# Two decoder layers with indexed sparse attention: one of the seven row sets of a threshold search is counted on GpSimd

## The chip, the core and the metric

The kernel runs on one core of one Trainium2 chip. The metric is the device time of one execution in microseconds (us); the core has the engines TensorE (PE in the profile), VectorE (DVE), ScalarE (ACT), GpSimd (POOL) and SyncE (SP), which run their own instruction streams and meet at semaphores.

## What is computed

Two layers of a hybrid decoder. Each normalizes, projects once, feeds three mixers (indexed sparse attention, a state-space scan, causal pooling), projects back and ends with a gated feed-forward block. The change lies in the sparse attention, where each query attends only to its best 256 keys by an indexer score. In the reference that is, cut down:

```python
def blk(args):                                   # prompt, 1024 tokens
    sc = indexer_scores(qib, wb, k_idx)
    sc = jnp.where((key_pos[None, :] <= pos[:, None])[None], sc, -jnp.inf)
    _, idx = lax.top_k(sc, topk)                 # topk = 256
    valid = idx <= pos[None, :, None]
    return sparse_attend(qb, _gather_rows(k, idx), _gather_rows(v, idx), valid)
...
# sample, 8 sequences of 4 tokens over 4096 cached keys each: the same with paged keys and values
_, idx = lax.top_k(sc, topk)
```

## The kernel before

**The search.** No sorted list is made. For every query row (128 rows on the 128 partitions) the kernel looks for the 256th largest score, bit by bit. The scores are kept as integer codes that sort as the floats do (`codes(j)`), in seven sets: j = 0 to 5 are the prompt's blocks of 128 queries, with P * (j + 3) keys, so 384, 512, 640, 768, 896 and 1024 columns; j = 6 is the sample, with 1056 columns. The blocks of the first 256 queries need no search. There are PASSES = 32 passes in each layer, 16 over the upper 16 bits (read as int16, every second half-word) and 16 over the lower ones. Each pass compares every set with a candidate (`cand`, a column of `srch` for each set), counts the columns below it, and sets or leaves one bit. Pass i + 1 can't begin before all seven counts of pass i are in.

**Who counts.** `tally` (L2629 to L2642) on VectorE counts sets 6, 0, 1 and 2, each with one instruction that compares and sums (L2635). ScalarE counts the sets of `SIGNED = (3, 4, 5)` with a Sign activation that sums (L1902), widest first. For set 6 the rows' partial counts are summed over partitions by a small TensorE product (`count`, L1345), which waits for VectorE's first instruction of the pass. `counts_in` (L2656 to L2661) takes that sum into the table of counts (L2659), waits for ScalarE's three, and then L2682 compares the counts with their limits and L2684 makes the new candidates; `thr_ready` releases ScalarE for the next pass. Every fourth pass from pass 6 on, VectorE also evicts two banks of logits within the pass (`logits_in`, L2627).

**What runs beside it.** The search shares its passes with the sample's key work. In pass i, after its count, TensorE turns the key tile i - 1 in two halves (`keys`; transposes at L843) and multiplies the halves turned before with the queries (L1370); then it does a piece of the next modulation (L997), for which SP's queue brings 512 KB of weights a pass. ScalarE copies the two turned halves out (L1893) behind its three counts, and only then turns to the next pass.

**GpSimd's queue.** In this stretch it does nothing but issue indirect gathers: `rows_of` (L725) brings the key tile n into one of four buffers once TensorE has released it (`s_kv_used`, incremented by the first L1370 product of a later tile). 32 key tiles, then 32 value tiles, which wait for later stages. It issues them in this order, written out by hand:

```python
passed(pool, l, 6)
for n in range(K_TILES):
    pool.wait_ge(s_kv_used, l * 64 + n + 5)
    rows_of(k_rows, n % 4, n // 16, n // 4 % 4, n % 4)
```

After pass 15 VectorE rewrites the codes for the lower digit (L2696, 6.5 us), and after pass 31 it makes the selection masks (L2726 to L2734).

Of the kernel before, what the change touches and what calls it, by code (L numbers as in the profile page):

```python
# [8 lines left out]
I16, U16 = mybir.dt.int16, mybir.dt.uint16  # L9
# [5 lines left out]
P = 128  # L15
# [33 lines left out]
ROT_DMAS = (2, 4, 4, 4, 4, 4, 4, 4)  # L49


SIGNED = (3, 4, 5)
PASSES = 32
HALF = PASSES // 2
SEL_ORDER = (5, 4, 3, 2, 1, 0, 6)
# [284 lines left out]
def build(nc, a, o):  # L340
    ctx = ExitStack()
    with ctx:
        def sem(name):
            return ctx.enter_context(nc.semaphore(name))
# [31 lines left out]
        def S(off, width, p0=0, n=P):  # L376
            t, _, off = place(off)
            return t[p0:p0 + n, off:off + width]
# [60 lines left out]
        col_in = sem("col_in")  # L439
        y_act, y_dve, s_y = sem("y_act"), sem("y_dve"), sem("s_y")  # L440
        chunk_summed = sem("chunk_summed")
        ada_done, ada_rows, sel_ready, neg_ready = sem("ada_done"), sem("ada_rows"), sem("sel_ready"), sem("neg_ready")
        FENCES = 5
        N_OUT, N_TAIL = 7, 9
# [53 lines left out]
        O_PTT = [[R(14, 1024 * (4 + 2 * t + g)) for g in range(2)] for t in range(2)]  # L498
        O_M1, O_RS = R(21, 800), R(23, 512)
        neg_s = S(O_NEG, 528).bitcast(BF16)  # L500

        block = ctx.enter_context(nc.Block())

# [15 lines left out]
        def passed(eng, l, k, pre=1):  # L519

            eng.wait_ge(fence, (l * FENCES + (FENCE_OF[k] + pre)) * 2)
# [99 lines left out]
        def _(pool):  # L621
# [28 lines left out]
            for l in range(DEPTH):  # L650
# [71 lines left out]
                def rows_of(rows, buffer, gq, oc, j):  # L722
                    b = 4 * gq + j
                    settle(pool)
                    pool.indirect_dma_start(  # L725
                        out=S(O_KV[buffer], 1024), out_offset=None, in_=rows,
                        in_offset=bass.IndirectOffsetOnAxis(ap=page_idx[:, b * OCT + oc:b * OCT + oc + 1], axis=0),
                    ).then_inc(s_kv[buffer], 16)

                passed(pool, l, 6)  # L730
                for n in range(K_TILES):
                    pool.wait_ge(s_kv_used, l * 64 + n + 5)
                    rows_of(k_rows, n % 4, n // 16, n // 4 % 4, n % 4)
                for n in range(K_TILES):
                    if n < 4:
                        pool.wait_ge(neg_ready, l * 7 + 7)
                    elif n < 8:
                        pool.wait_ge(heads_read, l * 8 + MASK_USED[n - 4])
                    elif n < 12:
                        pool.wait_ge(logits_ready, l * 64 + 64)  # L740
                    elif n < 16:
                        pool.wait_ge(heads_done, l * 8 + 8)
                    else:
                        pool.wait_ge(s_kv_used, l * 64 + (8 + K_TILES) + n - 15)
                    rows_of(v_rows, n % 16, n // 16, n // 4 % 4, n % 4)
# [33 lines left out]
        M_X, M_POS, M_NEG, M_EXPA = (O_SMALL + i for i in (12, 48, 84, 120))  # L779
        S_SUM, S_NMX, S_RS = O_SMALL + 84, O_SMALL + 100, O_SMALL + 102  # L780
        M_RAW, M_NEED = O_SMALL + 132, O_SMALL + 140
        O_HIST, O_REJ, O_ABOVE = O_SMALL + 12, R(9), R(9, 128)
        M_MX, M_NMX, M_SUM, M_RS, M_SMX = (O_SMALL + i for i in (148, 156, 12, 28, 36))

        ACR, XDT, BTK = ((R(2), R(2, 512)), (R(8, 512), R(8, 768)), (R(10, 256), R(10, 384)))
# [15 lines left out]
        def score(j):  # L801

            return S(O_SS, TOK) if j == 6 else S(R(10, S_OFF[j + 2]), P * (j + 3))

        def codes(j):

            return S(R(17), TOK) if j == 6 else S(H(0, S_OFF[j + 2]), P * (j + 3))

        def digits(j, i):

            if i >= HALF:
                return codes(j)
            return codes(j).bitcast(I16)[:, 1::2]

        def counted(j, i):

            return S(O_HIST + 7 * (i % HALF) + j, 1)

        def slog(gq, oc):

# [796 lines left out]
        def _(act):  # L1617
# [114 lines left out]
            for l in range(DEPTH):  # L1732
# [162 lines left out]
                for i in range(PASSES):  # L1895
                    if i == HALF:
                        modulation_rows(w_empty, ada_base(l) + 2 * KD)
                        modulation_columns(SEARCH_ROWS[l][0][1])
                    act.wait_ge(thr_ready, l * PASSES + (i + 1))
                    for j in SIGNED[::-1]:  # L1900
                        junk = S(O_JUNK + 1296 + (S_OFF[j + 2] - S_OFF[5]) // 2, P * (j + 3) // 2).bitcast(BF16)
                        act.activation(junk, digits(j, i), ACT.Sign, bias=srch[:, 0, j:j + 1], scale=-1.0,  # L1902
                                       accum_out=counted(j, i)).then_inc(sign_counted, 1)
                    if i:
                        keys_copied(i - 1)
# [191 lines left out]
        def _(dve):  # L2097
# [157 lines left out]
            for l in range(DEPTH):  # L2255
# [373 lines left out]
                def tally(i, sets):  # L2629


                    for j in sets:
                        n = TOK if j == 6 else P * (j + 3)
                        junk = S(O_JUNK + (768 if j == 6 else S_OFF[j + 2] // 2), n // 2).bitcast(BF16)
                        ins = dve.tensor_scalar(junk, digits(j, i), cand[:, j:j + 1], None, ALU.is_lt, ALU.add,  # L2635
                                                accum_out=S(M_RAW, 1) if j == 6 else counted(j, i))
                        if j == 6:
                            ins.then_inc(count_raw, 1)
                            if i > 5 and i % 4 == 2:
                                logits_in((i - 6) // 4)  # L2640
                        else:
                            step.only(ins)  # L2642
# [1 line left out]
                step.only(dve.tensor_copy(cand, C("cand_h", 7)))  # L2644
                step.wait()
                dve.sem_inc(thr_ready, 1)
                tally(0, (0, 1, 2))
                bank = Dr.next()
                read(dve.tensor_tensor(S(O_SS + 1024, NS, 96, 32), B(bank, [[1, NS]], 0, 96, 32), C("causal_s", NS, 0, 96, 32), ALU.add))
                ended(dve, l, 6)  # L2650
# [5 lines left out]
                def counts_in(i):  # L2656

                    dve.wait_ge(count_sum, l * (PASSES + 1) + (i + 1))
                    step.only(dve.tensor_copy(counted(6, i), XB[:, 0:1]))  # L2659
                    dve.wait_ge(sign_counted, l * 3 * PASSES + 3 * (i + 1))  # L2660
                    step.wait()  # L2661

                def above(limit, out):
# [11 lines left out]
                for i in range(PASSES):  # L2675
                    low = i // HALF
                    bit = 32768.0 / 2 ** (i % HALF)
                    tally(i, (6, 0, 1, 2) if i else (6,))
                    if bit > 1:
                        step.only(dve.tensor_scalar(base, cand, -0.5 * bit, None, ALU.add))  # L2680
                    counts_in(i)
                    step(dve.tensor_tensor(hit, S(O_HIST + 7 * (i % HALF), 7), room if low else C("limit", 7), ALU.is_le))  # L2682
                    if bit > 1:
                        step(dve.scalar_tensor_tensor(out=cand, in0=hit, scalar=bit, in1=base, op0=ALU.mult, op1=ALU.add))  # L2684
                        dve.sem_inc(thr_ready, 1)  # L2685
                        continue
                    step(dve.tensor_tensor(cand, cand, hit, ALU.add))
                    if not low:


                        step(dve.scalar_tensor_tensor(out=prefix, in0=cand, scalar=-1.0, in1=C("half", 7), op0=ALU.add, op1=ALU.add))
                        above(many_limits, first)
                        step.only(dve.tensor_tensor(room, first, C("limit", 7), ALU.add))
                        for j in (5, 4, 3, 6, 0, 1, 2):
                            x = codes(j)
                            step.only(dve.scalar_tensor_tensor(out=x, in0=x.bitcast(I16)[:, 1::2], scalar=prefix[:, j:j + 1],  # L2696
                                                               in1=x.bitcast(U16)[:, 0::2], op0=ALU.is_equal, op1=ALU.mult))
                        step(dve.tensor_copy(cand, C("cand_l", 7)))
                        dve.sem_inc(thr_ready, 1)
                    else:  # L2700


                        above(many_rooms, over)
                        step(dve.tensor_tensor(over, over, first, ALU.add))
                        step(dve.tensor_tensor(over, over, C("share", 7), ALU.mult))
                        step(dve.tensor_scalar(need, over, -1.0, float(TOPK), ALU.mult, ALU.add))
                        step(dve.scalar_tensor_tensor(out=base, in0=cand, scalar=-1.0, in1=C("half", 7), op0=ALU.add, op1=ALU.add))
                        hi, lo, tmp = (code[:, k, 0:7] for k in range(3))
                        step.only(dve.tensor_copy(hi, prefix))
                        step(dve.tensor_copy(lo, base))  # L2710
                        step(dve.tensor_scalar(hi, hi, 16, None, ALU.logical_shift_left))
                        step(dve.tensor_tensor(hi, hi, lo, ALU.bitwise_or))
                        step(dve.tensor_scalar(tmp, hi, 31, 0x7fffffff, ALU.arith_shift_right, ALU.bitwise_and))
                        step(dve.tensor_tensor(hi, hi, tmp, ALU.bitwise_xor))
# [295 lines left out]
```

## Time and profile before

| | us |
|---|---|
| median of 3 runs | 3243.0 (3237.93 to 3244.01) |
| profiled execution, span from first to last instruction | 3218.5 |
| the median run less that span | 24.5 |
| search of layer 1, first tally to last decision | 157.2 |
| search of layer 2, the same | 158.2 |

The profile gives for the profiled execution its span alone. The runs above were timed in other executions, and the 24.5 us between their median and the span (19.4 to 25.5 over the three) are taken as what lies around the span. TensorE is busy for 94% of the span, VectorE for 50%, ScalarE for 41% and GpSimd for 8%. In a timeline row the columns are the start (us from the span's start), the duration in us, engine, line, operation, output and input with their shapes, and how many instructions of that kind are merged in the row; in brackets stands how long the engine was idle before it and who released it. Durations of consecutive VectorE and ScalarE instructions overlap by up to 0.1 us, so that the distance of two starts is the better price of one in a row of them.

### The profile page before, as it was taken

How to read it: one execution, taken by the hardware profiler on the slowest of the kernel's cores; microseconds unless marked ns; L12 is line 12 of the kernel's file. 1: busy time of each engine (PE TensorE's matmuls, PEld its weight loads, DVE VectorE, ACT ScalarE, POOL GpSimd, SP SyncE). 2: the span in 40 equal slices, each digit the busy share in tenths (PEclk: the TensorE clock that was granted, in tenths of full speed). 3: DMA queues.
4: the chain of work that ended last, by engine and by line, in shares of the span. 5: the costliest groups of instructions: out<-in, count | busy, mean ns of one | idle time of the engine just before them, and what ended most of it. 6: DMA issues, size and time to landing. Idle time of an engine off the chain costs nothing.

```text
span 3218.5 us, 56238 instructions
## 1 busy us (share of the span) xinstructions
PE 3014.0 (94%) x20185; PEld 2635.5 (82%) x20185; DVE 1604.0 (50%) x3493; ACT 1334.5 (41%) x2398; POOL 262.7 (8%) x334
## 2 busy tenths in 40 slices
PE   7999878889999999999989997889899999999998
PEld 5899433558999999999989963346599999999998
DVE  4565699764722322322556567986474222222234
ACT  4433688665522122122443247866564211211234
POOL 1012321011000000000000141100300000000000
PEclk8999989989999999999999998999899999999999
DMA  6622365026311111111432343620642111111124
GB/s 201 163 65 69 108 236 184 2 100 196 99 52 43 48 46 43 48 46 46 116 89 55 69 131 132 209 92 2 230 129 63 45 46 50 46 42 52 46 72 139
DMA packets 356491, 293.60 MB, mean 91 GB/s; under 512 B 85288, under 2 KB 319206, under 8 KB 356024
## 3 DMA queue, kind: packets, MB, share of 16 engines
q1 hardware_dynamic: 325036, 186.21, 19.8%
q0 software_dynamic: 31152, 104.76, 10.5%
q8 instruction: 112, 1.84, 0.2%
q14 instruction: 83, 0.68, 0.1%
q10 hardware_dynamic: 108, 0.11, 0.0%
HBM read 273.33 MB, written 9.78 MB: 88 GB/s over the span
## 4 chain that ended last, share of the span: by engine, by line
PE 64%; DVE 6%; issue 3%; ACT 2%; DMA 1%; POOL 0%; DVEq 0%; ACTq 0%; POOLq 0%; SPq 0%
PE bank L859 44%; PE bank L876 11%; PE bank L843 2%; DVE arena L2635 2%; PE bank L1436 1%; PE bank L1410 1%; DMA arena<-in_cache_v,page_idx 1%; PE bank L917 1%; ACT arena L1902 1%; DVE w_lo L2107 1%; PE bank L1241 0%; PE bank L1370 0%; PE bank L1499 0%; POOL arena L725 0%; ACT w_hi L1629 0%
## 5 line engine op out<-in xcount | busy, mean ns | idle before, releaser
L859 PE MATMUL bank<-h_hi,w_hi 128*128 128x352 f32 x2736 | 891.7, 326 | 11.7 <-DVE arena L2261 7.2
L859 PE MATMUL bank<-h_lo,w_hi 128*128 128x352 f32 x2736 | 880.0, 322 | 0.0
L859 PE MATMUL bank<-h_hi,w_lo 128*128 128x352 f32 x2736 | 879.2, 321 | 0.0
L2107 DVE TENSOR_TENSOR w_lo<-weights,w_hi 128x1024 fp32r<-128x1024 f32 x250 | 306.4, 1225 | 678.0 <-ACT w_hi L1629 671.5
L859 PEld LDWEIGHTS bank<-h_hi,w_hi 128*128 128x128 f32 x2736 | 515.9, 189 | 17.2 <-issue 13.7
L859 PEld LDWEIGHTS bank<-h_lo,w_hi 128*128 128x128 f32 x2736 | 516.5, 189 | 0.3
L859 PEld LDWEIGHTS bank<-h_hi,w_lo 128*128 128x128 f32 x2736 | 515.2, 188 | 0.0
L1629 ACT ACTIVATE w_hi<-weights 128x1024 fp32r<-128x1024 f32 x250 | 264.1, 1056 | 453.3 <-PE bank L859 294.6
L843 PEld LDWEIGHTS bank<-arena 128*128 128x128 f32 (+2 forms) x1717 | 199.3, 148 | 163.3 <-issue 95.3
L843 PE MATMUL bank<-arena 128*128 128x128 f32 (+2 forms) x1717 | 271.1, 290 | 46.1 <-ACT arena L1939 15.8
L876 PE MATMUL bank<-g_hi,w_hi 128*128 128x352 f32 (+2 forms) x768 | 255.7, 333 | 11.1 <-DVE arena L767 5.4
L876 PE MATMUL bank<-g_lo,w_hi 128*128 128x352 f32 (+2 forms) x768 | 249.3, 325 | 0.0
L876 PE MATMUL bank<-g_hi,w_lo 128*128 128x352 f32 (+2 forms) x768 | 249.0, 324 | 0.0
L2864 DVE SCALAR_TENSOR_TENSOR stream<-bank,arena,stream 128x352 f32<-128x352 f32 (+3 forms) x192 | 109.8, 572 | 259.7 <-PE bank L859 200.4
L2014 ACT ACTIVATE g_hi<-arena 128x352 f32 (+1 forms) x132 | 65.8, 498 | 401.1 <-DVEq L2909 401.1
L2908 DVE TENSOR_TENSOR arena<-arena,bank 128x352 f32<-128x352 f32 x132 | 68.8, 522 | 313.1 <-PE bank L859 311.8
L2635 DVE TENSOR_SCALAR_CACHE_REDUCE arena<-arena,srch 128x384 bf16<-128x384 int16 (+7 forms) x256 | 213.1, 884 | 10.9 <-DVE srch L2684 10.1
L859 PE MATMUL bank<-g_hi,w_hi 128*128 128x352 f32 x672 | 216.9, 323 | 0.0
L859 PE MATMUL bank<-g_lo,w_hi 128*128 128x352 f32 x672 | 215.5, 321 | 0.0
L859 PE MATMUL bank<-g_hi,w_lo 128*128 128x352 f32 x672 | 215.3, 320 | 0.0
L1902 ACT ACTIVATE arena<-arena,srch 128x1024 bf16<-128x1024 int16 (+5 forms) x192 | 197.4, 1032 | 24.3 <-DVEq L2685 14.1
L2009 ACT ACTIVATE arena<-bank 128x352 f32<-128x352 f32 x132 | 61.3, 464 | 320.4 <-PE bank L859 311.0
(396 smaller groups left out, 4369.6 us busy)
## 6 DMA issues: line engine op xcount, KB each, us to landing
arena<-in_w_ada SPq DMA_DIRECT2D x96, 512.0 KB, 4.5
weights<-in_w_down SPq DMA_DIRECT2D x48, 512.0 KB, 3.9
weights<-in_w_gate SPq DMA_DIRECT2D x44, 512.0 KB, 3.8
weights<-in_w_up SPq DMA_DIRECT2D x44, 512.0 KB, 3.8
weights<-in_w_in SPq DMA_DIRECT2D x66, 256.0 KB, 3.8
weights<-in_w_down SPq DMA_DIRECT2D x32, 448.0 KB, 3.6
weights<-in_w_out SPq DMA_DIRECT2D x96, 128.0 KB, 2.9
weights<-in_w_out SPq DMA_DIRECT2D x48, 256.0 KB, 3.1
```

What stands on the lines that cost most here:

```text
L843: return pe.transpose(out, in_, C("ident", n, 0, 0, n))
L859: mm = pe.matmul(bank[:, 0:TC], wt[:, w], xt[:, x], start=(k + m == 0), stop=(k == n_k - 1 and m == 2))
L876: mm = pe.matmul(bank[:, 0:wide], wt[:, w], xt[:, x], start=(k + m == 0), stop=(k == KD - 1 and m == 2))
L917: mm = pe.matmul(banks[u][2][:, 0:TC], wt[:, w], xt[:, x], start=(k + m == 0), stop=(k == KD - 1 and m == 2))
L1629: act.activation(w_hi[:, w], S(O_W + n % 2 * UNIT, UNIT), ACT.Copy).then_inc(unit_hi, 1)
L1902: act.activation(junk, digits(j, i), ACT.Sign, bias=srch[:, 0, j:j + 1], scale=-1.0, accum_out=counted(j, i)).then_inc(sign_counted, 1)
L2009: A.done(act.activation(S(R(16, c * TC), TC), bank[:, 0:TC], ACT.Silu), wait=True)
L2014: act.activation(g_hi[:, bass.ds(slot * TOK + c * TC, TC)], S(R(17, c * TC), TC), ACT.Copy).then_inc(tile_hi, 1)
L2107: dve.tensor_tensor(w_lo[:, w], S(O_W + n % 2 * UNIT, UNIT), w_hi[:, w].bitcast(F32), ALU.subtract).then_inc(unit_lo, 1)
L2635: ins = dve.tensor_scalar(junk, digits(j, i), cand[:, j:j + 1], None, ALU.is_lt, ALU.add, accum_out=S(M_RAW, 1) if j == 6 else counted(j, i))
L2864: ins = dve.scalar_tensor_tensor(out=x, in0=bank[:, 0:w], scalar=S(O_MOD + 9 * (gate + j), 1), in1=x, op0=ALU.mult, op1=ALU.add)
L2908: read(dve.tensor_tensor(S(R(17, c * TC), TC), S(R(16, c * TC), TC), bank[:, 0:TC], ALU.mult))
```

## The change

Set 1 (512 columns) moves from VectorE to GpSimd, set 3 (768) from ScalarE to VectorE, and set 0 (384) from VectorE to ScalarE. On GpSimd comparing and summing are separate: it writes marks (1 where the code is below the candidate, as bf16), adds the upper half to the lower three times (256, 128, 64 columns), each step behind a semaphore wait on the one before, and leaves 64 partial sums, which VectorE adds up with a `tensor_reduce` in `counts_in`, behind one more wait. GpSimd's counts are put between its gathers: `pool_count(0)` ahead of the fence, `pool_count(n - 2)` ahead of the wait and the issue of key tile n.

```diff
-SIGNED = (3, 4, 5)
+SIGNED = (0, 4, 5)
+POOLED = 1
+DVE_SETS = (2, 3)
...
+                def pool_count(i):
+
+                    pool.wait_ge(thr_ready, l * PASSES + (i + 1))
+                    pool.tensor_scalar(junk(POOLED), digits(POOLED, i), srch[:, 0, POOLED:POOLED + 1], None, ALU.is_lt).then_inc(pool_marked, 1)
+                    x = junk(POOLED)
+                    for k, w in enumerate((256, 128, 64)):
+                        pool.wait_ge(pool_marked, 3 * (l * PASSES + i) + k + 1)
+                        pool.tensor_tensor(x[:, 0:w], x[:, 0:w], x[:, w:2 * w], ALU.add).then_inc(pool_marked if w > 64 else pool_counted, 1)
+
+                pool_count(0)
                 passed(pool, l, 6)
                 for n in range(K_TILES):
+                    if n > 2:
+                        pool_count(n - 2)
                     pool.wait_ge(s_kv_used, l * 64 + n + 5)
                     rows_of(k_rows, n % 4, n // 16, n // 4 % 4, n % 4)
+                for i in range(K_TILES - 2, PASSES):
+                    pool_count(i)
...
-                tally(0, (0, 1, 2))
+                tally(0, DVE_SETS)
...
                     dve.wait_ge(sign_counted, l * 3 * PASSES + 3 * (i + 1))
+                    dve.wait_ge(pool_counted, l * PASSES + (i + 1))
+                    step.only(dve.tensor_reduce(counted(POOLED, i), junk(POOLED)[:, 0:64], AX.X, ALU.add))
                     step.wait()
...
-                    tally(i, (6, 0, 1, 2) if i else (6,))
+                    tally(i, (6, *DVE_SETS) if i else (6,))
```

The rest of the diff moves the helpers `codes`, `digits` and `counted` up so that GpSimd's block can use them, and makes `junk(j)`, where the compared columns are written, one function for all three engines. The tables of limits follow `SIGNED` by themselves.

## Rows read from the trace of the kernel before

**Rows 1.** Page, part 4: the chain that ended last, share of the span by engine.

```profile
PE 64%; DVE 6%; issue 3%; ACT 2%; DMA 1%; POOL 0%; DVEq 0%; ACTq 0%; POOLq 0%; SPq 0%
```

**Rows 2.** Search of layer 1: busy PE, PEld, DVE, ACT, POOL; clock, DMA share, GB/s.

```profile
396.88:554.04 157.16, 126.27 (x704) 52.68 (x705) 139.80 (x412) 134.60 (x262) 31.05 (x32) 0.92 0.63 215
```

**Rows 3.** Timeline of VectorE, layer 1: starts of passes 6 to 10, pass 7 in detail.

```profile
430.78 1.31 DVE L2635 TENSOR_SCALAR_CACHE_REDUCE arena<-arena,srch 128x1056 bf16<-128x1056 int16 x1 [0.17 <-DVE srch L2684]
...
436.01 1.31 DVE L2635 TENSOR_SCALAR_CACHE_REDUCE arena<-arena,srch 128x1056 bf16<-128x1056 int16 x1 [0.17 <-DVE srch L2684]
...
437.25 0.61 DVE L2635 TENSOR_SCALAR_CACHE_REDUCE arena<-arena,srch 128x384 bf16<-128x384 int16 x1
...
437.78 0.74 DVE L2635 TENSOR_SCALAR_CACHE_REDUCE arena<-arena,srch 128x512 bf16<-128x512 int16 x1
...
438.45 0.87 DVE L2635 TENSOR_SCALAR_CACHE_REDUCE arena<-arena,srch 128x640 bf16<-128x640 int16 x1
...
439.25 0.17 DVE L2680 TENSOR_SCALAR srch<-srch 128x7 f32<-128x7 f32 x1
439.32 0.15 DVE L2659 COPY arena<-bank 128x1 f32<-128x1 f32 x1
439.50 0.17 DVE L2682 TENSOR_TENSOR srch<-arena 128x7 f32<-128x7 f32 x1
...
440.04 1.31 DVE L2635 TENSOR_SCALAR_CACHE_REDUCE arena<-arena,srch 128x1056 bf16<-128x1056 int16 x1 [0.17 <-DVE srch L2684]
...
443.65 0.17 DVE L2682 TENSOR_TENSOR srch<-arena 128x7 f32<-128x7 f32 x1
...
444.18 1.31 DVE L2635 TENSOR_SCALAR_CACHE_REDUCE arena<-arena,srch 128x1056 bf16<-128x1056 int16 x1 [0.17 <-DVE srch L2684]
...
448.22 1.31 DVE L2635 TENSOR_SCALAR_CACHE_REDUCE arena<-arena,srch 128x1056 bf16<-128x1056 int16 x1 [0.17 <-DVE srch L2684]
```

**Rows 4.** Timeline of ScalarE, layer 1: pass 8.

```profile
440.35 1.14 ACT L1902 ACTIVATE arena<-arena,srch 128x1024 bf16<-128x1024 int16 x1
...
441.49 1.03 ACT L1902 ACTIVATE arena<-arena,srch 128x896 bf16<-128x896 int16 x1
...
442.51 0.92 ACT L1902 ACTIVATE arena<-arena,srch 128x768 bf16<-128x768 int16 x1
...
443.43 1.06 ACT L1893 ACTIVATE arena<-bank 128x512 f32<-128x512 f32 x2
```

**Rows 5.** Timeline of TensorE, layer 1: pass 8 and the count of pass 9.

```profile
441.41 0.38 PE L1345 MATMUL bank<-arena 128*128 128x1 f32 x2 [0.18 <-DVE arena L2635]
...
442.22 1.05 PE L1370 MATMUL bank<-arena 128*32 128x512 f32 x2
...
445.56 0.38 PE L1345 MATMUL bank<-arena 128*128 128x1 f32 x2 [0.29 <-DVE arena L2635]
```

**Rows 6.** Timeline of GpSimd, layer 1: a gather behind another, and one in pass 8.

```profile
407.32 0.94 POOL L725 DMA_INDIRECT arena<-in_cache_k,page_idx  x1 [0.30 <-issue]
...
444.08 0.94 POOL L725 DMA_INDIRECT arena<-in_cache_k,page_idx  x1 [3.08 <-PE bank L1370]
```

**Rows 7.** VectorE's groups of instructions, by form: count, busy us, mean ns of one.

```profile
L2780 DVE TENSOR_REDUCE arena<-arena 128x1 f32<-128x2 f32 x64 | 6.9, 150 | 1.3 <-DVE arena L2776 0.2
...
L2394 DVE TENSOR_TENSOR arena<-arena 128x256 f32<-128x256 f32 x16 | 6.8, 425 | 0.5
...
L2548 DVE TENSOR_TENSOR arena<-arena 128x128 f32<-128x128 f32 x12 | 3.5, 292 | 0.4
...
L2671 DVE TENSOR_REDUCE srch<-arena 128x7 f32<-128x112 f32 x4 | 1.4, 354 | 0.1
...
L767 DVE MEMSET arena<- 128x1 f32 x20 | 1.2, 59 | 0.4
...
L2595 DVE TENSOR_SCALAR arena<-arena 128x512 int32<-128x512 int32 x2 | 0.8, 421 | 0.0
```

**Rows 8.** GpSimd's only kind of instruction that computes: one of its groups.

```profile
L2997 POOL MEMSET const-float32-1.0<- 128x1 f32 x1 | 0.1, 101 | 0.0
```

More of the change, by code:

```diff
@@ L441, in build @@
         chunk_summed = sem("chunk_summed")
+        pool_marked, pool_counted = sem("pool_marked"), sem("pool_counted")
         ada_done, ada_rows, sel_ready, neg_ready = sem("ada_done"), sem("ada_rows"), sem("sel_ready"), sem("neg_ready")
@@ L500, in build, with codes, digits, counted @@
         neg_s = S(O_NEG, 528).bitcast(BF16)
+        O_HIST, O_REJ, O_ABOVE = O_SMALL + 12, R(9), R(9, 128)
+        def codes(j):
+            return S(R(17), TOK) if j == 6 else S(H(0, S_OFF[j + 2]), P * (j + 3))
+        def digits(j, i):
+            if i >= HALF:
+                return codes(j)
+            return codes(j).bitcast(I16)[:, 1::2]
+        def counted(j, i):
+            return S(O_HIST + 7 * (i % HALF) + j, 1)
+        def junk(j):
+            n = TOK if j == 6 else P * (j + 3)
+            return S(O_JUNK + (768 if j == 6 else S_OFF[j + 2] // 2 + (528 if j > 2 else 0)), n // 2).bitcast(BF16)
         block = ctx.enter_context(nc.Block())
@@ L781, in build @@
         M_RAW, M_NEED = O_SMALL + 132, O_SMALL + 140
-        O_HIST, O_REJ, O_ABOVE = O_SMALL + 12, R(9), R(9, 128)
         M_MX, M_NMX, M_SUM, M_RS, M_SMX = (O_SMALL + i for i in (148, 156, 12, 28, 36))
@@ L803, in score @@
             return S(O_SS, TOK) if j == 6 else S(R(10, S_OFF[j + 2]), P * (j + 3))
[L805 to L817, printed above, removed]
         def slog(gq, oc):
@@ L1900, in _ @@
                     for j in SIGNED[::-1]:
-                        junk = S(O_JUNK + 1296 + (S_OFF[j + 2] - S_OFF[5]) // 2, P * (j + 3) // 2).bitcast(BF16)
-                        act.activation(junk, digits(j, i), ACT.Sign, bias=srch[:, 0, j:j + 1], scale=-1.0,
+                        act.activation(junk(j), digits(j, i), ACT.Sign, bias=srch[:, 0, j:j + 1], scale=-1.0,
                                        accum_out=counted(j, i)).then_inc(sign_counted, 1)
@@ L2632, in tally @@
                     for j in sets:
-                        n = TOK if j == 6 else P * (j + 3)
-                        junk = S(O_JUNK + (768 if j == 6 else S_OFF[j + 2] // 2), n // 2).bitcast(BF16)
-                        ins = dve.tensor_scalar(junk, digits(j, i), cand[:, j:j + 1], None, ALU.is_lt, ALU.add,
+                        ins = dve.tensor_scalar(junk(j), digits(j, i), cand[:, j:j + 1], None, ALU.is_lt, ALU.add,
                                                 accum_out=S(M_RAW, 1) if j == 6 else counted(j, i))
```

## The prediction

> **What bounds the kernel now.** I read the chain that ended last first: 64% of the span is TensorE, 6% VectorE, 2% ScalarE and 0% GpSimd [rows 1]. So an edit to the counting engines pays only where TensorE is not the bound, and that is inside the two searches. The busy times by stretch show the search of layer 1: of 157.16 us TensorE is busy for 126.27, VectorE for 139.80, ScalarE for 134.60 and GpSimd for 31.05 [rows 2]. VectorE and ScalarE are both near full, TensorE not far below, and GpSimd has room: that is what the change goes for. The search of layer 2 looks the same, so I work with layer 1 and double.
>
> The timelines give the period. Passes 6 to 10 start at 430.78, 436.01, 440.04, 444.18 and 448.22 [rows 3]: 5.23, 4.03, 4.14 and 4.04 us, a cycle of four of 17.44. The 5.23 is the pass in which VectorE also evicts two banks of logits. In pass 7 nothing waits: set 6 takes 1.24 (start to start), set 0 0.53, set 1 0.67, set 2 0.80, and the small instructions 0.79 (439.25 to 440.04), which is 4.03. The 4.14 of pass 8 is ScalarE's: its counts begin at 440.35, which is 4.34 after the start of pass 7, since the second copy of a key half ends then. They last 3.08 to 443.43 [rows 4], and VectorE's decision follows 0.22 later at 443.65, and pass 9 another 0.53 later [rows 3]. So there are two bounds: 4.03 for a pass by VectorE, 4.34 + 3.08 + 0.22 + 0.53 = 8.17 for two short passes by ScalarE. TensorE does its share from 441.41 on; the next begins at 445.56 after 0.29 idle [rows 5], so it is busy for some 3.86 of a pass.
>
> **VectorE's part.** It gives up set 0 (0.53) and set 1 (0.67) and gets set 3 with 768 columns. From 384 to 512 to 640 columns each 128 cost 0.13, so set 3 is 0.93, and the three edits save 0.27. Added is the reduce of 64 columns. The rows bound it: 0.150 for 2 columns, 0.354 for 112 columns into 7 results [rows 7]. Along the line of the counts, 1.04 ns a column, 64 columns into one result are 0.15 + 0.065 = 0.215; I take this, as it too has one result. It stands in line between the copy (439.32) and the decision (439.50): 0.07 to issue behind the copy, 0.215, 0.03 to hand over, in place of 0.18, so 0.14 more (0.07 to 0.27 by the bounds). A short pass by VectorE becomes 4.03 - 0.27 + 0.14 = 3.90, the long one 5.10.
>
> **ScalarE's part.** Set 0 takes the place of set 3: 1.14, 1.02 and 0.92 for 1024, 896 and 768 columns [rows 4] make 0.107 for 128, so set 0 is 0.60 and the three are 2.76, 0.32 less. But the reduce is queued behind the wait for ScalarE too, and 0.22 to the decision becomes 0.22 + 0.24, as the copy is long done. Two short passes by ScalarE become 4.34 + 2.76 + 0.46 + 0.53 = 8.09, only 0.08 less than 8.17. If the rest were free, a cycle would be 5.10 + 8.09 + 3.90 = 17.09, which is 0.35 less than 17.44. There are 32 passes a layer, of which about 24 lie in such cycles (passes 2 to 5 and those around the rewrite of the codes are set by TensorE and the key tiles): 12 cycles over both layers, so 4.2 us, and about 1 us more in the rest. **The most that this change can bring is some 5 us**, and 9 if VectorE alone set every pass (0.14 times 64).
>
> **GpSimd's part: what a count costs.** The trace shows no comparison and no addition on GpSimd, so C, the time of mark and three folds, must be bounded. From below: the same work at VectorE's rates, 0.74 for 512 columns [rows 3], 0.425 for an addition of 256 and 0.292 of 128 [rows 7], and 0.23 for 64 by the same slope, 1.69 in all, and 3 hand-overs of 0.03: 1.8. From above: half a microsecond on top of each instruction, half of what a gather occupies GpSimd for (0.94) [rows 6], which makes 3.7. The only computing instruction on both engines is a memset of one element, 0.101 on GpSimd [rows 8] against 0.059 on VectorE [rows 7]; it is fixed cost alone. I take half again VectorE's time, 1.5 x 1.69 + 0.09 = 2.6, in the lower half because that nearest row shows a small fixed cost.
>
> The Trainium skill, GPSIMD Engine Reference, section Performance versus the Vector engine, has the two-input addition 1.96 times slower than on VectorE, and its section When to use GPSIMD calls one-input work roughly line-rate and advises against folds of this kind there. By it the estimate would be 0.74 + 1.96 x 0.95 = 2.6 before the hand-overs, 2.7 with them, and the sum below would be 2 or 3 us higher.
>
> **GpSimd's part: what it stands behind.** A count takes its place in a queue. TensorE releases the tile with the first L1370 pair of pass 8, which ends at 443.27 [rows 5], and the gather starts at 444.08 and lasts 0.94 [rows 6]. That is 4.04 after the start of pass 8. In the new order `pool_count(8)` comes first, then the wait for that release, then the gather, and only then `pool_count(9)`. So the wait, which cost nothing before, now holds the next count: it can't begin before 4.04 + 0.94 + 0.05 = 5.03 after the start of pass 8, although its candidate is there about a microsecond earlier. Then C, 0.10 to wake VectorE, the reduce 0.24 and 0.53 follow, so two short passes take 5.90 + C by GpSimd. Up to C = 2.2 that is under ScalarE's 8.09 and free; at 2.6 it is 8.50. The cycle is then 5.10 + 8.50 + 3.90 = 17.50 against 17.44: 12 cycles make 0.7 us, and the long pass hides its own count (GpSimd is free 5.03 after the start of the pass before, the reduce is due over 4 us into the long one).
>
> A gather comes later only if the count ahead of it ends later than the release. Even then a key tile is used only two passes later, about 8 us. SP's queue and the value gathers are not moved; `pool_count(0)` runs while GpSimd waited for the fence anyway. These I cost at nothing. **The sum:** against the span of 3218.5, +0.7 in the cycles and about as much less in the other passes, where only the gain of the edits counts. The span stays at 3218.5 to 3219.5; with the 24.5 us that lie around it before, 3243.5.
>
> **The rivals.**
> (a) GpSimd is about as fast as VectorE, C at most 2.2: then the two ScalarE and VectorE bounds hold and the gain is 4 to 6 us, up to 9 where the reduce is at its lower bound. For it: the small memset, and that both ends of my estimate are loose. About 3238.
> (b) **A count is late**: C of 2.8 or more. Then it also ends after the release and delays the gather behind it, which delays the next count, and the queue of GpSimd, 1.34 + C long (0.94, 0.35 ahead of a gather, 0.05 behind), is the bound. The count of pass 8 begins 5.03 - 3.90 = 1.13 into it, the gather 0.35 after its end, the count of pass 9 another 0.99 later, and pass 10 begins 0.87 after that one's end: passes 8 and 9 take 3.34 + 2C, and a cycle with the pass before and the long one 12.34 + 2C: 18.34 at C = 3.0 and 19.34 at 3.5, which is 11 to 23 us over 12 cycles and a quarter more with the other passes, 3257 to 3272; at 3.7 it is 3285. The point from which it decides is C = 2.55, where 5.90 + C + 9.00 is 17.44. For it: five engine hand-overs in line, any of which may cost several tenths; against it: GpSimd is idle for 126 of 157 us [rows 2], so the room is there if each step is short.
> (c) GpSimd is held off while VectorE counts. A TENSOR_SCALAR without a sum (L2595) does 512 columns in 0.421 [rows 7], twice the rate of a count's 0.74 [rows 3], so a faster mode exists and the counts don't run in it. If the counts held GpSimd off all the same, its work would fall behind 2.97 us of tallies: 2.97 + 2.6 + 0.87 = 6.4 a pass, 2.1 more than 4.36, 135 us in all, 3378. The Trainium skill, GPSIMD Engine Reference, section Key points, lets the two contend in a two-port mode of VectorE or with two SBUF inputs; by that rule the counts, slower than L2595, are no such case.
> (d) TensorE becomes the bound: 3.86 against 3.90, but over a cycle 15.4 against 17.5. It could take back 0.1 a pass of the gain of (a), and gives no time of its own.
>
> **How the numbers follow.** A measurement of this kernel can tell about 0.2%, 6.5 us, from no change. The forecast (C from 2.2 to 2.8, 3238 to 3249) has 0.45; (a) 0.22, and about half of it comes out over 6.5 us with the reduce and my offsets on the good side; (b) 0.29; (c) 0.04. Of the forecast's 0.45 some 0.04 falls on either side, as the reduce at its bounds moves most passes by -0.07 to +0.13. So faster 0.11 + 0.04 = 0.15, slower 0.29 + 0.04 + 0.04 = 0.37, no change 0.48. The range leaves out (c), the slow half of (b) above C = 3.2 (18.74 a cycle, 16 us and a quarter more, 3263), and the best of (a): 3236 to 3263.
>
> **What would show it.** Right: short passes alternate around 3.9 and 4.6, the 4.6 ending on GpSimd's last fold; mark plus folds take 2.6; the next count starts within 0.1 of a gather's end. Gathers still start 4.0 after a pass. If passes are 3.9 and 4.2 and end on ScalarE, C was too high (a). If all short passes are over 4.3 and the gathers start behind the folds, it is (b). If a mark's duration changes with what VectorE does, it is (c). Wrong altogether: the search's stretches are shorter by over 5 us each, or time moves outside of them.

## The result and the profile after

The changed kernel takes 3271.2 us (median of 4 runs, 3266.0 to 3275.7) against 3243.1 us: a ratio of 1.0079 with a 95% interval of 1.0062 to 1.0097, so some 28 us slower (20 to 31). I had forecast no change, 3243.5, with a chance of 0.37 for slower, and the time lies above the range (3236 to 3263) too.

First the page of the changed kernel: its busy times and the chain that ended last, which answers to [rows 1].

```profile
PE 3024.9 (93%) x20185; PEld 2636.1 (81%) x20185; DVE 1601.6 (49%) x3429; ACT 1320.3 (40%) x2398; POOL 457.7 (14%) x590
...
PE 76%; DVE 7%; POOL 7%; issue 6%; ACT 3%; SPq 1%; another core or an unknown queue 0%; DMA 0%; DVEq 0%; ACTq 0%; POOLq 0%
```

GpSimd has gone from 262.7 to 457.7 us of work, which is no harm in itself; but it now stands in the chain with 7%, where it had 0%. Next, GpSimd's groups by form (count, busy us, mean ns of one; then the idle time before them and its causes).

```profile
L749 POOL DMA_INDIRECT arena<-in_cache_k,page_idx x64 | 66.2, 1034 | 48.5 <-issue 31.8 <-DVE arena L805 8.9 <-PE bank L1393 7.9
...
L757 POOL TENSOR_SCALAR arena<-arena,srch 128x512 bf16<-128x512 int16 x32 | 50.4, 1575 | 53.5 <-DVEq L2666 52.2
L757 POOL TENSOR_SCALAR arena<-arena,srch 128x512 bf16<-128x512 f32 x32 | 50.4, 1574 | 19.1 <-DVEq L2721 15.2 <-DVEq L2707 2.7
L761 POOL TENSOR_TENSOR arena<-arena 128x256 bf16<-128x256 bf16 x64 | 42.8, 669 | 5.3
...
L761 POOL TENSOR_TENSOR arena<-arena 128x128 bf16<-128x128 bf16 x64 | 27.3, 426 | 5.0
L761 POOL TENSOR_TENSOR arena<-arena 128x64 bf16<-128x64 bf16 x64 | 19.5, 304 | 5.0
```

Here L757 is the mark and L761 are the folds, so this is the price that the trace of before could not show. A mark of 512 columns takes 1.575 us, whether the codes are int16 at every second half-word or float32 in a row; VectorE compares *and* sums as many in 0.74 [rows 3]. The folds are 0.669, 0.426 and 0.304. Now one cycle of four passes on VectorE, from pass 10 (layer 1) on, with the reduces of the three short passes; the columns are those of [rows 3].

```profile
453.20 1.31 DVE L2655 TENSOR_SCALAR_CACHE_REDUCE arena<-arena,srch 128x1056 bf16<-128x1056 int16 x1 [0.18 <-DVE srch L2706]
...
457.51 0.21 DVE L2682 TENSOR_REDUCE arena<-arena 128x1 f32<-128x64 bf16 x1
...
458.31 1.31 DVE L2655 TENSOR_SCALAR_CACHE_REDUCE arena<-arena,srch 128x1056 bf16<-128x1056 int16 x1 [0.18 <-issue]
...
461.79 0.22 DVE L2682 TENSOR_REDUCE arena<-arena 128x1 f32<-128x64 bf16 x1 [0.29 <-POOL arena L761]
...
462.59 1.31 DVE L2655 TENSOR_SCALAR_CACHE_REDUCE arena<-arena,srch 128x1056 bf16<-128x1056 int16 x1 [0.18 <-DVE srch L2706]
...
466.84 0.22 DVE L2682 TENSOR_REDUCE arena<-arena 128x1 f32<-128x64 bf16 x1 [0.90 <-POOL arena L761]
...
467.64 1.31 DVE L2655 TENSOR_SCALAR_CACHE_REDUCE arena<-arena,srch 128x1056 bf16<-128x1056 int16 x1 [0.18 <-DVE srch L2706]
...
471.74 0.22 DVE L2682 TENSOR_REDUCE arena<-arena 128x1 f32<-128x64 bf16 x1 [0.90 <-POOL arena L761]
...
472.54 1.31 DVE L2655 TENSOR_SCALAR_CACHE_REDUCE arena<-arena,srch 128x1056 bf16<-128x1056 int16 x1 [0.18 <-DVE srch L2706]
```

Passes 10 to 13 take 5.11, 4.28, 5.05 and 4.90 us, a cycle of 19.34 against 17.44 before (the change's cycles from passes 6, 10, 22 and 26 take 19.04 to 19.34). In the long pass (458.31 less 453.20) the reduce at 457.51 waits for nobody. In each short one VectorE has been idle for 0.29 to 0.90 us when the reduce starts, and the releaser is a fold. GpSimd in the same stretch:

```profile
457.43 1.00 POOL L749 DMA_INDIRECT arena<-in_cache_k,page_idx  x1 [0.44 <-issue]
458.47 1.58 POOL L757 TENSOR_SCALAR arena<-arena,srch 128x512 bf16<-128x512 int16 x1
460.13 1.56 POOL L761 TENSOR_TENSOR arena<-arena 128x256 bf16<-128x256 bf16 x3
462.47 1.01 POOL L749 DMA_INDIRECT arena<-in_cache_k,page_idx  x1 [0.78 <-issue]
463.52 1.57 POOL L757 TENSOR_SCALAR arena<-arena,srch 128x512 bf16<-128x512 int16 x1
465.18 1.56 POOL L761 TENSOR_TENSOR arena<-arena 128x256 bf16<-128x256 bf16 x3
467.37 1.01 POOL L749 DMA_INDIRECT arena<-in_cache_k,page_idx  x1 [0.64 <-issue]
```

Mark, 0.08, three folds make 3.22 (463.52 to 466.74); the gather is issued 0.44 later at the least, takes 1.01, and 0.04 after it the next mark begins. That is a loop of 4.71 us. This is rival (b).

Two gathers come later still, with 0.78 and 0.64 idle ahead of them. What releases their tiles is the first pair of L1393's products of the pass, on TensorE:

```profile
460.49 1.05 PE L1393 MATMUL bank<-arena 128*32 128x512 f32 x2
...
464.78 1.05 PE L1393 MATMUL bank<-arena 128*32 128x512 f32 x2
```

The pairs end at 461.54 and 465.83, and a gather that waits for nothing else starts 0.81 behind such an end (443.27 and 444.08 in [rows 5] and [rows 6]). The gather at 462.47 could start at 462.13 by the folds and at 462.35 by the release, so it waited some 0.2 for the release. The one at 467.37 starts 1.54 behind its pair: its 0.64 is no wait for TensorE. Gathers in passes 12 and 13 are as late in behind (0.56 and 0.63) and in set0_behind (0.50 and 0.57, where 0.37 is the usual), below; no run shows why.

Over all passes, from the start of pass 0 to that of pass 31, the two searches take 158.5 and 158.2 us, together 316.7.

The profiled execution of before is a poor one to set against that: its span was 3218.5, while the medians differ by less. I therefore took another trace of the kernel before (first experiment): 143.8 and 145.6, together 289.4. The trace shown ahead of the prediction has 145.6 and 146.2, together 291.9. So a sum over the searches carries some 3 us of scatter between executions of one kernel, and all of it lies in the first six passes and in passes 15 to 18, around the rewriting of the codes. I call the others (6 to 14 and 19 to 30 of both layers) the steady passes: they take 185.1 in both traces of before and 202.0 in the change, 16.9 more. The other twenty passes take 114.7 against 104.3 (control) and 106.8. Together the searches have grown by 25 to 27 us, nearly the whole loss of 28.

### The profile page after: what moved, and what is told of

Read it like the earlier page. It is cut to its first block, busy times and chain, and to the rows that moved or that the text cites. A ratio compares the mean times of both kernels' runs of the same rounds, so it can differ in the third digit from the quotient of the medians.

```text
span 3264.2 us, 56496 instructions
## 1 busy us (share of the span) xinstructions
PE 3024.9 (93%) x20185; PEld 2636.1 (81%) x20185; DVE 1601.6 (49%) x3429; ACT 1320.3 (40%) x2398; POOL 457.7 (14%) x590
## 4 chain that ended last, share of the span: by engine, by line
PE 76%; DVE 7%; POOL 7%; issue 6%; ACT 3%; SPq 1%; another core or an unknown queue 0%; DMA 0%; DVEq 0%; ACTq 0%; POOLq 0%
PE bank L882 48%; PE bank L899 11%; PE bank L866 5%; POOL arena L757 3%; POOL arena L761 2%; PE bank L1433 2%; PE bank L1459 2%; POOL arena L749 2%; PE bank L1522 1%; PE bank L1264 1%; DVE w_lo L2129 1%; PE bank L940 1%; ACT arena L1961 1%; PE bank L1471 1%; ACT w_hi L1652 1%
## 5 line engine op out<-in xcount | busy, mean ns | idle before, releaser
L2655 DVE TENSOR_SCALAR_CACHE_REDUCE arena<-arena,srch 128x640 bf16<-128x640 int16 (+5 forms) x192 | 196.1, 1065 | 11.5 <-DVE srch L2706 10.0
L1924 ACT ACTIVATE arena<-arena,srch 128x1024 bf16<-128x1024 int16 (+5 forms) x192 | 177.2, 924 | 36.0 <-DVEq L2721 12.3
```

The costliest lines, as they stand in the source:

```text
L1924: act.activation(junk(j), digits(j, i), ACT.Sign, bias=srch[:, 0, j:j + 1], scale=-1.0, accum_out=counted(j, i)).then_inc(sign_counted, 1)
L2655: ins = dve.tensor_scalar(junk(j), digits(j, i), cand[:, j:j + 1], None, ALU.is_lt, ALU.add, accum_out=S(M_RAW, 1) if j == 6 else counted( ...
```

## The experiments

For each kernel I give the two searches together (pass 0 to pass 31, both layers), the steady passes alone, the mean of eight cycles (from passes 6, 10, 22 and 26 of both layers) and the ratio to the kernel before with its interval. The ratio is to runs of the kernel before made beside the same experiment; their median is 3244.0 for the experiments from control to no_gathers, 3250.0 from one_fold to set0_behind, and 3244.2 for sampled_again, set0_again and set0_reduce_first.

| run | searches, us | steady passes, us | mean cycle, us | ratio |
|---|---|---|---|---|
| control | 289.4 | 185.1 | 17.47 | 1.0003 (0.9993 to 1.0014) |
| the change | 316.7 | 202.0 | 19.22 | 1.0079 (1.0062 to 1.0097) |
| sampled | 283.4 | 180.7 | 17.05 | 0.9998 (0.9984 to 1.0012) |
| sampled_again | 285.9 | 180.7 | 17.05 | 1.0004 (0.9990 to 1.0017) |
| behind | 308.5 | 199.6 | 19.03 | 1.0057 (1.0036 to 1.0078) |
| no_gathers | 288.4 | 184.1 | 17.39 | 1.0005 (0.9991 to 1.0019) |
| one_fold | 296.7 | 191.2 | 18.09 | 1.0034 (1.0023 to 1.0045) |
| one_fold_behind | 292.4 | 186.9 | 17.63 | 0.9998 (0.9988 to 1.0008) |
| two_folds_behind | 289.5 | 185.3 | 17.53 | 0.9990 (0.9979 to 1.0002) |
| set0_behind | 287.1 | 182.7 | 17.25 | 0.9974 (0.9965 to 0.9984) |
| set0_again | 284.3 | 182.7 | 17.25 | 0.9982 (0.9969 to 0.9995) |
| set0_reduce_first | 282.7 | 180.8 | 17.04 | 0.9988 (0.9977 to 0.9998) |

**control**, the kernel before, unchanged.

> The kernel before, unchanged, for a trace of it on the same chip. The profiled execution of the changed kernel is 45.7 us longer than that of before (3264.2 against 3218.5), while the medians differ by 28.1; in the searches I find some 25 us, the rest between and behind them. Theory: the changed kernel loses time in the searches alone, and the span of 3218.5 was an execution some 20 us faster than the usual one: the span here is 3232 to 3242, the searches as before (pass 1 to pass 31 in 142.8 and 143.4 us), the stretches between them as in the changed kernel. Rival: the change costs 20 us outside the searches (clock of TensorE, weights that come later): the span is 3218 to 3222 and the stretches between the searches are shorter than in the changed kernel by 6 us or more. Ratio 1.000.

Span and clock of this execution, from the view of the cores:

```profile
core 0: 3242.1 us, clock 0.965
```

The span is 3242.1, where the front page's was 3218.5, and the first theory holds: the time outside the searches is not the change's. It also corrects a reading of mine: 2.2 to 2.3 us lie between a run's time and its span in the runs of the kernel before, and 1.8 in those of the changed kernels, not 24.5. The trace shown ahead of the prediction was of an execution some 20 us faster than the runs beside it; why is not shown. Its passes are the same as here (17.44 a cycle), so the terms of the sum stand; only the 24.5 was wrong.

**sampled**: how much is there to win if GpSimd costs nothing?

```diff
-                    pool.tensor_scalar(junk(POOLED), digits(POOLED, i), srch[:, 0, POOLED:POOLED + 1], None, ALU.is_lt).then_inc(pool_marked, 1)
-                    x = junk(POOLED)
-                    for k, w in enumerate((256, 128, 64)):
-                        pool.wait_ge(pool_marked, 3 * (l * PASSES + i) + k + 1)
-                        pool.tensor_tensor(x[:, 0:w], x[:, 0:w], x[:, w:2 * w], ALU.add).then_inc(pool_marked if w > 64 else pool_counted, 1)
+                    pool.tensor_scalar(junk(POOLED)[:, 0:64], digits(POOLED, i)[:, 0:64], srch[:, 0, POOLED:POOLED + 1], 8.0, ALU.is_lt, ALU.mult).then_inc(pool_counted, 1)
```

> GpSimd marks only the first 64 columns of set 1, weighted by 8, and folds nothing; sets, reduce, waits and gathers as in the change. The output differs (set 1 is counted on a sample). Queue theory (GpSimd's count of 3.23 us in line with a gather is the whole loss): with a count of 0.3 to 0.6 us the short passes fall to VectorE's 3.9 and ScalarE's pair of 8.1, a cycle of 17.1, 4 to 6 us less than before, ratio 0.998 to 0.999. Rival, that the moved sets, the reduce behind ScalarE's wait or the more crowded SBUF port cost the time: the ratio stays at 1.003 or more.

VectorE's starts of passes 7 to 11:

```profile
438.94 1.31 DVE L2651 TENSOR_SCALAR_CACHE_REDUCE arena<-arena,srch 128x1056 bf16<-128x1056 int16 x1 [0.18 <-DVE srch L2702]
...
442.85 1.31 DVE L2651 TENSOR_SCALAR_CACHE_REDUCE arena<-arena,srch 128x1056 bf16<-128x1056 int16 x1 [0.18 <-DVE srch L2702]
...
446.97 1.31 DVE L2651 TENSOR_SCALAR_CACHE_REDUCE arena<-arena,srch 128x1056 bf16<-128x1056 int16 x1 [0.18 <-DVE srch L2702]
...
450.88 1.31 DVE L2651 TENSOR_SCALAR_CACHE_REDUCE arena<-arena,srch 128x1056 bf16<-128x1056 int16 x1 [0.18 <-DVE srch L2702]
...
455.98 1.31 DVE L2651 TENSOR_SCALAR_CACHE_REDUCE arena<-arena,srch 128x1056 bf16<-128x1056 int16 x1 [0.18 <-issue]
```

Passes 7 to 10 take 3.91, 4.12, 3.91 and, the long one, 5.10: a cycle of 17.04 where the prediction had 17.09. GpSimd beside it, a gather and the short mark behind it:

```profile
443.00 1.00 POOL L749 DMA_INDIRECT arena<-in_cache_k,page_idx  x1 [3.34 <-PE bank L1389]
444.07 0.50 POOL L757 TENSOR_SCALAR arena<-arena,srch 128x64 bf16<-128x64 int16 x1
```

So VectorE's and ScalarE's terms were right: the moved sets and the reduce cost what they were summed at. VectorE's long pass is 5.10 here and 5.10 or 5.11 in the change, so the full count on GpSimd doesn't slow VectorE's instructions down either. The steady passes are 4.4 us shorter than before, in this run and in sampled_again, and the whole searches 6.0 and 3.5. Yet the ratio is 1.000, twice. The lower clock of these runs goes with part of that; see the last section.

> sampled once more, unchanged. Its searches were 6 us shorter, but the ratio was 0.9998. If the time outside the searches merely scatters from run to run, the ratio comes out nearer to 0.998 here; if something in this kernel gives the gain back outside the searches, it stays at 1.000.

**behind**: the order of count and gather.

```diff
-                    if n > 2:
-                        pool_count(n - 2)
+                    if n > 1:
+                        pool_count(n - 1)
...
-                for i in range(K_TILES - 2, PASSES):
+                for i in range(K_TILES - 1, PASSES):
```

> As the change, but count n - 1 instead of n - 2 stands ahead of gather n, so that the tile has been released when GpSimd comes to the gather. Queue theory as saturated (count 3.23, 0.45, gather 1.01, 0.04 in a loop of 4.7 us): the wait for the release is no part of the loop, short passes stay near 4.7, a cycle 18.8 instead of 19.0, ratio 1.006 to 1.008. Rival (the step of my prediction): the count stands behind the wait for the release, and it is this wait that costs: the cycle falls below 18.2, ratio below 1.005.

```profile
457.75 1.01 POOL L749 DMA_INDIRECT arena<-in_cache_k,page_idx  x1 [0.44 <-issue]
458.80 1.58 POOL L757 TENSOR_SCALAR arena<-arena,srch 128x512 bf16<-128x512 int16 x1
460.46 1.56 POOL L761 TENSOR_TENSOR arena<-arena 128x256 bf16<-128x256 bf16 x3
462.46 1.00 POOL L749 DMA_INDIRECT arena<-in_cache_k,page_idx  x1 [0.43 <-issue]
```

The gather at 462.46 starts 0.44 after the fold's end (460.46 + 1.56 = 462.02), with no wait for the release, and the loop is 4.71. Where the change had 5.05 and 4.90 the passes are now 4.74 and 4.79. In the steady passes 2.4 us come back, 0.2 a cycle as expected, and 14.5 remain. In the other twenty passes 5.7 come back, more than the scatter of 3 and more than I had expected; what there makes the difference is not shown. The wait that my prediction put first is real but the smaller part.

**no_gathers**: the count without the gathers of key tiles in its queue (those of value tiles stay, behind the last count). The key tiles are plain rows on SP's queue, so other keys are used.

```diff
                     modulation(O_ADA[u % 2], w_full[u % 2], layer_of, first + u % (2 * KD))
+                    sp.wait_ge(s_kv_used, l * 64 + u + 5)
+                    settle(sp)
+                    sp.dma_start(S(O_KV[u % 4], 1024), flat_rows[P * u:P * u + P]).then_inc(ada_full[4 + u % 4], 16)
...
-                    rows_of(k_rows, n % 4, n // 16, n // 4 % 4, n % 4)
```

> As the change, but the key tiles are not gathered on GpSimd: SP's queue loads as many bytes in plain rows behind each modulation load. The keys differ, so does the output. Queue theory: GpSimd has only its count, a short pass is the 4.28 us that it takes where the queue is free (mark 0.16 after the start, folds end at 3.38, reduce, decision), a cycle 5.1 + 3 x 4.28 = 17.9, 6 to 9 us over before, ratio 1.002 to 1.003. Rival, that the count alone is too slow or slows the other engines: the ratio stays at 1.006 or more. Second rival: SP's loads come late (each waits for a release) and TensorE waits for DMA at the start of its transposes.

GpSimd in pass 8 and the start of pass 9 (here L761 is the mark and L765 the folds), then VectorE:

```profile
441.76 1.56 POOL L761 TENSOR_SCALAR arena<-arena,srch 128x512 bf16<-128x512 int16 x1 [0.88 <-DVEq L2706]
443.41 1.56 POOL L765 TENSOR_TENSOR arena<-arena 128x256 bf16<-128x256 bf16 x3
445.85 1.56 POOL L761 TENSOR_SCALAR arena<-arena,srch 128x512 bf16<-128x512 int16 x1 [0.88 <-DVEq L2706]
```

```profile
441.79 1.31 DVE L2654 TENSOR_SCALAR_CACHE_REDUCE arena<-arena,srch 128x1056 bf16<-128x1056 int16 x1 [0.18 <-DVE srch L2705]
...
445.07 0.22 DVE L2681 TENSOR_REDUCE arena<-arena 128x1 f32<-128x64 bf16 x1
...
445.87 1.31 DVE L2654 TENSOR_SCALAR_CACHE_REDUCE arena<-arena,srch 128x1056 bf16<-128x1056 int16 x1 [0.18 <-DVE srch L2705]
```

The mark begins with the pass (441.76 against 441.79), the folds end 3.18 after it at 444.97, the reduce follows 0.10 later and the next pass at 445.87: 4.09, and the short steady passes are 4.09 but for a few. I had expected 4.28, forgetting that those 0.16 to 0.19 were still the gather's. With the same slow count the loss is gone (184.1 in the steady passes against 185.1). The count of 3.22 us fits into a pass, though it costs it 0.19 over VectorE's 3.90; the count and a gather do not fit. That SP's loads come late, my second rival, did not show: TensorE's only waits for a DMA in the search of layer 1 sum to 0.7 us, and they are for modulation weights.

**one_fold** and **one_fold_behind**: the wait alone, with a count short enough that the loop is no bound.

```diff
-                    for k, w in enumerate((256, 128, 64)):
+                    for k, w in enumerate((256,)):
...
-                    step.only(dve.tensor_reduce(counted(POOLED, i), junk(POOLED)[:, 0:64], AX.X, ALU.add))
+                    step.only(dve.tensor_reduce(counted(POOLED, i), junk(POOLED)[:, 0:256], AX.X, ALU.add))
```

> As the change, but GpSimd folds once (256) and VectorE reduces 256 columns. From the runs so far: mark 1.58, gap 0.09, fold 0.67, so a count of 2.33; the reduce is 0.42 instead of 0.22, VectorE's short pass 4.10, the long one 5.30. GpSimd's loop would be 2.33 + 1.50 = 3.83 and no bound. If the count behind the wait for the release counts as my prediction had it, two short passes are 4.05 + 1.01 + 0.05 + 2.33 + 1.10 = 8.54 and a cycle 5.30 + 8.54 + 4.10 = 17.9, ratio 1.002 (7 us over before). Rival: the wait for the release costs nothing: then as the next kernel, 17.7 or less.

> As one_fold, with count n - 1 ahead of gather n, so that no count stands behind a wait for a release. GpSimd is then no bound at all (a gather ends 3.81 after a pass starts, the next candidate is there at 3.95); VectorE and ScalarE give 5.30 + 8.29 + 4.10 = 17.7 a cycle, ratio 1.001. The distance to one_fold, 0.2 to 0.3 us a cycle, is the price of the wait. If the queue did not matter both would be the same.

GpSimd in one_fold, then in one_fold_behind:

```profile
442.86 1.01 POOL L749 DMA_INDIRECT arena<-in_cache_k,page_idx  x1 [1.75 <-PE bank L1393]
443.91 1.57 POOL L757 TENSOR_SCALAR arena<-arena,srch 128x512 bf16<-128x512 int16 x1
445.56 0.67 POOL L761 TENSOR_TENSOR arena<-arena 128x256 bf16<-128x256 bf16 x1
```

```profile
439.58 1.56 POOL L757 TENSOR_SCALAR arena<-arena,srch 128x512 bf16<-128x512 int16 x1 [1.81 <-DVEq L2707]
441.23 0.67 POOL L761 TENSOR_TENSOR arena<-arena 128x256 bf16<-128x256 bf16 x1
442.49 1.00 POOL L749 DMA_INDIRECT arena<-in_cache_k,page_idx  x1 [0.59 <-issue]
443.68 1.56 POOL L757 TENSOR_SCALAR arena<-arena,srch 128x512 bf16<-128x512 int16 x1 [0.20 <-issue]
```

In the first GpSimd stands idle for 1.75 until TensorE's release, and the next mark begins only behind the gather. Two short passes are 8.55 (442.89 to 451.44) where the prediction's chain, with the measured prices, gives 8.54. In the second the tile is free already, and the mark at 443.68 begins with its pass (VectorE starts at 443.70), as the one at 439.58 does: it waits for its candidate. The wait for the release costs 0.46 a cycle in the mean and 4.3 us in the searches, all of it in the steady passes.

**two_folds_behind**: the loop again, shorter.

> As behind, with two folds (256, 128) and a reduce of 128 columns (0.28): a count of 2.84, GpSimd's loop 4.34, four of them 17.36; VectorE 3.97 and 5.17. Queue theory: a cycle of 17.4 to 17.5, as before the change (17.44), ratio 0.999 to 1.001. If a pass costs by the count's latency and not by the loop, short passes are 4.1 or less and the cycle 17.2.

A cycle of 17.53 and 185.3 in the steady passes: as expected, nothing gained and nothing lost. Against behind the count is 0.38 shorter (a fold of 0.30 and a hand-over of 0.08) and the mean cycle 1.50, nearly four times 0.38: each pass pays for the loop almost in full.

**set0_behind**: the version that these prices point to.

```diff
-SIGNED = (0, 4, 5)
-POOLED = 1
+SIGNED = (1, 4, 5)
+POOLED = 0
...
-                    for k, w in enumerate((256, 128, 64)):
+                    for k, w in enumerate((192, 96,)):
...
```

> A version that might beat both: GpSimd counts set 0 (384 columns, folds 192 and 96, VectorE reduces 96), ScalarE sets 1, 4 and 5, VectorE 2, 3 and 6, count n - 1 ahead of gather n. Mark 1.27 by the slope from 64 columns (0.50) to 512 (1.58), folds 0.55 and 0.37, a count of 2.37, loop 3.87: no bound. ScalarE's pair is 8.20, VectorE's passes 3.93 and 5.13: a cycle of 17.26 against 17.44, 2 to 3 us less than before, ratio 0.999. If GpSimd's fixed costs are larger, the cycle is 17.44 or more and nothing is gained.

> set0_behind once more, unchanged. Its searches were 2 to 3 us shorter than those of before, but the ratio was 0.9974 (8 us). If the version is worth what its searches show, the ratio is 0.998 to 1.000 here; if there is a gain outside the searches that belongs to it, the ratio is 0.9974 again.

The cycle is 17.23 to 17.31 (expected 17.26), and the steady passes are 2.4 us shorter than before in both runs. The version beats both kernels by a little: 0.9974 and, in the second run, 0.9982, where no change is 1 and both intervals lie below it. The medians are 7 and 5 us shorter, the searches 2.3 and 5.1. Of the 7 us of the first run a part goes with a higher clock than beside it (last section), so its steady passes and the second run are the better measure.

**set0_reduce_first**: the same with the reduce ahead of the wait for ScalarE.

```diff
-                    dve.wait_ge(sign_counted, l * 3 * PASSES + 3 * (i + 1))
                     dve.wait_ge(pool_counted, l * PASSES + (i + 1))
                     step.only(dve.tensor_reduce(counted(POOLED, i), junk(POOLED)[:, 0:96], AX.X, ALU.add))
+                    dve.wait_ge(sign_counted, l * 3 * PASSES + 3 * (i + 1))
```

> As set0_behind, but VectorE waits for GpSimd's marks and reduces them before it waits for ScalarE's counts, so that the reduce no longer stands between ScalarE and the decision. In set0_behind the short passes are 3.94, 4.23, 3.94 and the 4.23 ends on ScalarE with the reduce (0.25) behind it. Theory: that pass falls to 4.0, a cycle from 17.24 to 17.0, 6 us less than before in the searches, some 3 us less than set0_behind, ratio about 0.2% below 1 or lower. Rival: the 4.23 is TensorE's, whose turned halves ScalarE copies, and stays.

VectorE at the end of a short pass, in set0_behind and in this kernel:

```profile
445.31 0.15 DVE L2679 COPY arena<-bank 128x1 f32<-128x1 f32 x1
445.65 0.25 DVE L2682 TENSOR_REDUCE arena<-arena 128x1 f32<-128x96 bf16 x1 [0.20 <-ACT arena L1924]
445.94 0.17 DVE L2704 TENSOR_TENSOR srch<-arena 128x7 f32<-128x7 f32 x1
```

```profile
444.83 0.15 DVE L2679 COPY arena<-bank 128x1 f32<-128x1 f32 x1
444.90 0.24 DVE L2681 TENSOR_REDUCE arena<-arena 128x1 f32<-128x96 bf16 x1
445.17 0.17 DVE L2704 TENSOR_TENSOR srch<-arena 128x7 f32<-128x7 f32 x1
```

Above, the reduce waits 0.20 for ScalarE and the decision comes 0.29 behind it; below, the reduce is right behind the copy. The pass of 4.23 is 4.04 and the cycle 17.01, as the theory had it: the reduce behind ScalarE's wait was the cost. It has the shortest searches of all, 282.7, but its ratio (0.9988) can't be told from set0_again's (0.9982).

## Why the prediction was wrong, point by point

- **The bound of the kernel before** held: two bounds, VectorE's 4.03 and ScalarE's pair, and TensorE no rival.
- **VectorE's and ScalarE's terms** held: 3.90 and 5.10 for VectorE's passes, measured 3.90 and 5.10 (sampled); ScalarE's pair 8.09, measured 8.03; the reduce 0.215, measured 0.22. Of the most to be won, "some 5 us", 4.2 were to lie in the cycles: the steady passes of sampled and sampled_again are 4.4 shorter.
- **What a count costs** is the step that failed. It took C = 2.6 between 1.8 and 3.7; measured 3.22. The folds were near (1.42 taken, 1.40 measured). The mark was not: 1.11 taken, 1.58 measured, which is 0.47 of the 0.62 that C was short. The three hand-overs are the rest: 0.03 each taken, 0.08 measured. "Half again VectorE's time" rested on a memset of one element, which is fixed cost alone, for work of which some two thirds are per column (by the rates in the last section). The estimate drawn from the Trainium skill, GPSIMD Engine Reference, section When to use GPSIMD, went wrong at the same place, as it took one-input work at line-rate: measured is 2.1 times VectorE's compare and sum. For the folds the Trainium skill, GPSIMD Engine Reference, section Performance versus the Vector engine, has 1.96 times, and the trace 1.57 (256 columns) and 1.46 (128), bfloat16 on GpSimd against the float32 additions of [rows 7]. In both the measurement decides.
- **What it stands behind**: the chain through the release was right (one_fold, 8.55 against 8.54) and was not what decided: in the change the folds end later than the release or within some 0.2 us of it, and the loop of GpSimd's queue, 4.71, is the bound. The forecast had that queue free for part of every pass and put the cost at 0.7 us.
- **Rival (b)** was what happened, at 0.29, and its price was still too low. With C = 3.22 its own formula gives 12.34 + 2 x 3.22 = 18.78 a cycle, which by its own reckoning is 3264. Measured is 19.34 in the cycle shown. It set the pass behind the long one at 3.90, but the count's own latency makes that 4.28: the mark starts 0.16 late behind the long pass's gather, then 3.22, 0.10 to wake VectorE and 0.80. And the loop's fixed part is 1.49, not 1.34, since a gather behind a count takes 1.01 and not 0.94 and starts 0.44 and not 0.35 behind it. (Its 3285 for C = 3.7 does not come out of the formula, which gives 19.74 a cycle and 3278.)
- **Rival (c)**, GpSimd held off by VectorE's counts, did not happen: a mark takes 1.56 to 1.58, whether VectorE's counts cover a third of it or all of it, and a fold of 128 columns 0.42 to 0.44 beside a count or beside none.
- **The range** ended at C = 3.2 with the low price. Measured are 16.9 us more in the steady passes, and 8 to 10 in the other twenty, where the forecast had a small gain and rival (b) a quarter of the cycles' loss. The 24.5 us around the span was a wrong reading, without weight in the difference that was forecast.

## What to carry to other kernels

When an engine gets work in between what it already does, add up its own loop first (count, hand-over, gather) and compare it with the period; a piece that fits the period by itself may not fit behind another. A price for streamed work must not be scaled from a one-element row: bound the rate per column and the fixed part separately, and give the pessimistic rate the larger weight if the margin is as thin as here (0.35 of 17.44 to win, some 5 us lost for each 0.1 us of count once the loop is the bound, by behind and two_folds_behind: 19.0 us over both searches for 0.38). And order the queue so that what a piece waits for has happened when the engine comes to it: in behind a count follows the gather whose tile was released two passes before its own, in the change the one whose tile is released only 3.2 us into the pass before its own.

## What the runs showed that I had not expected

- GpSimd's tensor_scalar with a comparison takes 0.50 us for 64 columns (sampled, where it multiplies as well), 1.24 for 384 (set0_behind) and 1.575 for 512: some 0.35 fixed and 2.4 ns a column (the last two alone give 2.6 ns and 0.24). Its bf16 addition of two inputs, 0.304, 0.426 and 0.669 for 64, 128 and 256, is 0.18 fixed and 1.9 ns a column. The instruction with one input is the slower of the two.
- The time of a run goes with TensorE's mean granted clock. Over the 26 runs of the kernel before beside control, time and clock correlate at -0.93, by about 1.9 us for 0.001 of the full clock; which brings about which is not shown. The median clock was 0.9655 in them and 0.963 in both sampled kernels, which by that slope is 4.6 us, most of the gain that sampled lost again. Beside set0_behind it was the other way: 0.964 against 0.962 for the kernel before, some 4 us of its 7. set0_again had 0.966 against 0.966, and set0_reduce_first 0.964 against 0.966. Whether a denser search lowers the clock that follows, or the kernels merely drew lower clocks, stays open; set0_again, with searches as short as sampled's and no lower clock, speaks against the first.
